# Spreading the expert gates in one pass of 40 groups instead of two passes, and starting the gathered sums inside it

## What was changed

All 128 first keys are done for a group at once: 40 groups, beside tiles 84 to 123 of the U pass. A gate matmul writes 128 columns instead of 64, a weighing 512 instead of 256 columns. The first keys of a group are compared and multiplied by the gates in four `tensor_scalar` instructions instead of two `tensor_tensor`. Tiles 84 to 127 are not computed yet when the pass begins: ScalarE fills their places in `W` with ones, the gates are multiplied into these, the Gelu of such a tile goes into one of four buffers (`fresh`), and VectorE multiplies it in when the tile is there (`blend`). The key scores, the lists and the exponentials come some tiles earlier. The sums begin at group 35 of the pass.

```diff
-    SCORES_AT, LISTS_AT, EXP_AT, HITS_AT = (12, 40), 82, (60, 80), (88, 4)
+    SCORES_AT, LISTS_AT, EXP_AT, HITS_AT = (12, 38), 78, (56, 75), 84
+    LATE, GELU_AT, SUMS_AT = 84, HITS_AT + 34, 35
...
-            if n == FREE_SCR:
+            if n == LATE:
                 a.wait_ge(lists_kept, 1)
+                fn(W[:, LATE:KEYS, :], ones[:, 0:1].unsqueeze(2).broadcast_to([P, KEYS - LATE, ND]),
+                   ACT.Copy).then_inc(ones_set, 1)
+            if n == GELU_AT:
+                a.wait_ge(act_ready, 1)
+                fn(act, act, ACT.Gelu).then_inc(gelu_ready, 1)
             a.wait_ge(used[r], PEER.used0 + i + 1)
-            fn(W[:, n, :], PS[:, n % 3, 0:ND], ACT.Gelu).then_inc(emptied[n % 3], 1)
-        a.wait_ge(act_ready, 1)
-        fn(act, act, ACT.Gelu).then_inc(gelu_ready, 1)
+            if n < LATE:
+                fn(W[:, n, :], PS[:, n % 3, 0:ND], ACT.Gelu).then_inc(emptied[n % 3], 1)
+            else:
+                if n >= LATE + 4:
+                    a.wait_ge(fresh_used, n - LATE - 3)
+                fn(fresh[:, n % 4, :], PS[:, n % 3, 0:ND], ACT.Gelu).then_inc(emptied[n % 3], 1)
...
-                last = mm(PS[:, 5 + g % 2, 64 * q:64 * q + 64], hits2[g % 2][:, q, :], hits1[g % 2][:, q // 2, q % 2, :],
+                last = mm(PS[:, 5 + g % 2, P * q:P * (q + 1)], hits2[g % 2][:, q, :], hits1[g % 2][:, q, :],
                           start=True, stop=True)
...
         for n in range(KEYS):
             r, i = dense_slot(V0 + n)
-            if 0 <= n - HITS_AT[1] < GROUPS:
-                spread_gates(GROUPS + n - HITS_AT[1])
-            if n == KEYS // 2:
-                pe.wait_ge(w_ready, 2 * GROUPS)
+            if n == LATE:
+                pe.wait_ge(fresh_used, KEYS - LATE)
...
-            quad = hits1[b]
-            own(v.tensor_tensor(quad, iota[:, 64 * half:64 * half + 64]...
-            v.tensor_tensor(quad, quad, lists[:, 2, t0:t0 + 4]..., ALU.mult).then_inc(hits_ready, 1)
+            for q in range(4):
+                last = v.tensor_scalar(hits1[b][:, q, :], iota, lists[:, 0, t0 + q:t0 + q + 1],
+                                       lists[:, 2, t0 + q:t0 + q + 1], ALU.is_equal, ALU.mult)
+            last.then_inc(hits_ready, 1)
...
+            if g:
+                dve.wait_ge(fresh_used, min(g, GROUPS - 2))
+            at = W[:, :, t0:t0 + 4]
+            v.tensor_tensor(at, at, PS[:, 5 + g % 2, :].rearrange("p (q i) -> p i q", q=4),
                             ALU.mult).then_inc(w_ready, 1)
+        def blend(n):
+            dve.wait_ge(emptied[n % 3], FILLS_U[n % 3] + n // 3 + 2)
+            dve.wait_ge(w_ready, n - LATE + 1 if n - LATE < GROUPS - 2 else GROUPS)
+            v.tensor_tensor(W[:, n, :], W[:, n, :], fresh[:, n % 4, :], ALU.mult).then_inc(fresh_used, 1)
...
-        kept_keys(KEYS // 2)
+        kept_keys(LATE)
         for g in range(GROUPS):
             find_hits(g)
-            if 104 + g < P:
-                expert_products(104 + g, 105 + g)
-            if 104 + g == P - 1:
+            if g >= 2:
+                blend(LATE + g - 2)
+            if 99 + g < P:
+                expert_products(99 + g, 100 + g)
+            if 99 + g == P - 1:
                 dve.wait_ge(used[gather_slot(P - 1)[0]], PEER.used0 + gather_slot(P - 1)[1] + 1)
                 dve.sem_inc(act_ready, 1)
+                own(v.memset(h2n, 0.0))
+            if g == SUMS_AT:
+                dve.wait_ge(gelu_ready, 1)
+                own(v.tensor_tensor(act, gate0, act, ALU.mult))
+            if g >= SUMS_AT:
+                expert_sums(g - SUMS_AT, g - SUMS_AT + 1)
+            if g == 1:
+                dve.wait_ge(ones_set, 1)
             if g:
                 weigh(g - 1)
         weigh(GROUPS - 1)
-        kept_keys(KEYS)
-        for g in range(GROUPS, 2 * GROUPS):
-            find_hits(g)
-            expert_sums(g - GROUPS, g - GROUPS + 1)
-            if g > GROUPS:
-                weigh(g - 1)
-        weigh(2 * GROUPS - 1)
-        expert_sums(GROUPS, P)
+        for n in range(LATE + GROUPS - 2, KEYS):
+            blend(n)
+            expert_sums(GROUPS - SUMS_AT + n - (LATE + GROUPS - 2), GROUPS - SUMS_AT + n - (LATE + GROUPS - 2) + 1)
+        expert_sums(GROUPS - SUMS_AT + KEYS - (LATE + GROUPS - 2), P)
```

More of the change, by code:

```diff
@@ L185, in build @@
     small = big[:, 18432:20480]
-    FREE_Q, FREE_SCR = 9728 // ND, 16384 // ND
+    FREE_Q = 9728 // ND
     h2n = vF[:, 0:D]
@@ L190, in build @@
     e1d, e2d, gate1, e1s, e2s = (cst[:, C_NTRI + n * P:C_NTRI + (n + 1) * P] for n in range(5))
+    fresh = cst[:, C_NTRI:C_NTRI + 4 * ND].rearrange("p (n t) -> p n t", n=4)
     v16 = small[:, 0:256].rearrange("p (k n) -> p k n", n=TOPK)
@@ L204, in build @@
     hits2 = [hT[:, 4 * n:4 * n + 4, 0:P] for n in range(2)]
-    hits1 = [hT[:, 8 + 2 * n:10 + 2 * n, 0:P].rearrange("p a (c i) -> p a c i", c=2) for n in range(2)]
+    hits1 = [hT[:, 8 + 4 * n:12 + 4 * n, 0:P] for n in range(2)]
     spreads = [hT[:, n, P:2 * P] for n in range(3)]
@@ L245, in build @@
         "gates_ready", "lists_done", "lists_kept", "hits_ready", "gw_done", "w_ready"))
+    ones_set, fresh_used = map(sem, ("ones_set", "fresh_used"))
     sums_ready, folded, fvar_ready, froot_ready, spread_ready, fcopy_ready, quarter_ready = map(sem, (
@@ L966, in _ @@
                 turn_lists()
-            if 0 <= n - HITS_AT[0] < GROUPS:
-                spread_gates(n - HITS_AT[0])
+            if 0 <= n - HITS_AT < GROUPS:
+                spread_gates(n - HITS_AT)
             pe.wait_ge(emptied[bank], fills[bank] + 1)
@@ L1388, in find_hits @@
         def find_hits(g):
-            half, t0, b = g // GROUPS, 4 * (g % GROUPS), g % 2
+            t0, b = 4 * g, g % 2
             if g >= 2:
@@ L1394, in find_hits @@
                             lists[:, 1, t0:t0 + 4].unsqueeze(2).broadcast_to([P, 4, P]), ALU.is_equal)
-            quad = hits1[b]
[L1396 to L1401, removed]
+            for q in range(4):
+                last = v.tensor_scalar(hits1[b][:, q, :], iota, lists[:, 0, t0 + q:t0 + q + 1],
+                                       lists[:, 2, t0 + q:t0 + q + 1], ALU.is_equal, ALU.mult)
+            last.then_inc(hits_ready, 1)
         def weigh(g):
-            half, t0 = g // GROUPS, 4 * (g % GROUPS)
+            t0 = 4 * g
             dve.wait_ge(gw_done, g + 1)
-            at = W[:, 64 * half:64 * half + 64, t0:t0 + 4]
-            v.tensor_tensor(at, at, PS[:, 5 + g % 2, 0:256].rearrange("p (q i) -> p i q", q=4),
+            if g:
+                dve.wait_ge(fresh_used, min(g, GROUPS - 2))
+            at = W[:, :, t0:t0 + 4]
+            v.tensor_tensor(at, at, PS[:, 5 + g % 2, :].rearrange("p (q i) -> p i q", q=4),
                             ALU.mult).then_inc(w_ready, 1)
+        def blend(n):
+            dve.wait_ge(emptied[n % 3], FILLS_U[n % 3] + n // 3 + 2)
+            dve.wait_ge(w_ready, n - LATE + 1 if n - LATE < GROUPS - 2 else GROUPS)
+            v.tensor_tensor(W[:, n, :], W[:, n, :], fresh[:, n % 4, :], ALU.mult).then_inc(fresh_used, 1)
         def kept_keys(count):
@@ L1440, in _ @@
             pass
-        spread(expert_products, 28, 52, [choose(0, 5, 8)] * 7)
-        spread(expert_products, 52, 76, [choose(1)] * 7)
-        spread(expert_products, 76, 98, [choose(2)] * 7)
+        spread(expert_products, 28, 50, [choose(0, 5, 8)] * 7)
+        spread(expert_products, 50, 72, [choose(1)] * 7)
+        spread(expert_products, 72, 93, [choose(2)] * 7)
         gates(0)
         gates(1)
-        expert_products(98, 102)
+        expert_products(93, 97)
         gates(2)
         dve.sem_inc(gates_ready, 1)
-        expert_products(102, 104)
+        expert_products(97, 99)
         dve.wait_ge(lists_done, 1)
@@ L1467, in _ @@
         weigh(GROUPS - 1)
-        own(v.memset(h2n, 0.0))
-        dve.wait_ge(gelu_ready, 1)
-        own(v.tensor_tensor(act, gate0, act, ALU.mult))
-        kept_keys(KEYS)
-        for g in range(GROUPS, 2 * GROUPS):
-            find_hits(g)
-            expert_sums(g - GROUPS, g - GROUPS + 1)
-            if g > GROUPS:
-                weigh(g - 1)
-        weigh(2 * GROUPS - 1)
-        expert_sums(GROUPS, P)
+        for n in range(LATE + GROUPS - 2, KEYS):
+            blend(n)
+            expert_sums(GROUPS - SUMS_AT + n - (LATE + GROUPS - 2), GROUPS - SUMS_AT + n - (LATE + GROUPS - 2) + 1)
+        expert_sums(GROUPS - SUMS_AT + KEYS - (LATE + GROUPS - 2), P)
         r, i = gather_slot(2 * P - 1)
```

## The program it belongs to

```python
top, sel = lax.top_k(cand, PEER_TOPK)
eidx = jnp.take_along_axis(cidx, sel, axis=-1)        # first key * 128 + second key
gate = jax.nn.softmax(top, axis=-1)
act = jax.nn.gelu(jnp.einsum('td,thkd->thk', hb, u_tab[eidx]), approximate=False)
wts = (gate * act).astype(hb.dtype)
return jnp.einsum('thk,thkd->td', wts, v_tab[eidx])
```

## The kernel as it stood

| what | value |
|---|---|
| time, median of 3 | 2209.49 us (2205.14 to 2209.78) |
| time of the profiled execution | 2211.82 us |
| its span | 2210.0 us |
| PE busy | 2047.2 us (93%) |
| VectorE busy | 1018.5 us (46%) |
| ScalarE busy | 144.7 us (7%) |
| GpSimd busy | 421.7 us (19%) |
| DMA | 784.66 MB, mean 355 GB/s |
| chain that ended last | PE 59%, DMA 32%, VectorE 4% |

### Profiler output for the unedited kernel

The page is one execution under the profiler, slowest core; times in us unless marked ns, Lnnn a source line. Parts: engine busy times, 40 slices in busy tenths (PEclk is TensorE's granted clock), DMA queues, the critical chain, the costliest instruction groups (busy, mean ns, idle before and its releaser), DMA issues.

```text
span 2210.0 us, 28195 instructions
## 1 busy us (share of the span) xinstructions
PE 2047.2 (93%) x11647; PEld 1358.6 (61%) x11647; DVE 1018.5 (46%) x1689; ACT 144.7 (7%) x346; POOL 421.7 (19%) x393
## 2 busy tenths in 40 slices
PE   5799999984998899999999999999999999999995
PEld 0266677752665477998989999997444433333333
DVE  0302000020002368767888847733777644444445
ACT  1100001020001200000001010000000000000001
POOL 0000232363000033222323311100111221111110
PEclk6899999997999899999999999999999999999998
DMA  9955697999563789999999999956999999999995
GB/s 390 421 213 228 237 379 314 387 353 378 211 240 159 321 347 402 421 421 420 416 421 420 420 386 395 401 209 247 370 380 378 365 422 422 421 421 421 421 421 200
DMA packets 123107, 784.66 MB, mean 355 GB/s; under 512 B 15408, under 2 KB 19632, under 8 KB 36480
## 3 DMA queue, kind: packets, MB, share of 16 engines
q1 hardware_dynamic: 67568, 447.37, 51.0%
q0 software_dynamic: 55440, 335.86, 37.3%
HBM read 777.90 MB, written 5.28 MB: 354 GB/s over the span
## 4 chain that ended last, share of the span: by engine, by line
PE 59%; DMA 32%; DVE 4%; POOL 2%; issue 2%; ACT 0%; SPq 0%; DVEq 0%; POOLq 0%; ACTq 0%
PE PS L677 22%; PE PS L973 17%; DMA ring<-peer_v,uidx 16%; DMA ring<-u_tiles 10%; PE PS L989 7%; DMA ring<-w_ada 4%; PE PS L951 3%; PE PS L603 3%; DVE big L1385 2%; POOL ring L361 2%; PE PS L992 2%; DMA ring<-cache_v,pg_i 1%; PE PS L703 1%; DMA ring<-cache_k,pg_i 1%; PE PS L898 1%
## 5 line engine op out<-in xcount | busy, mean ns | idle before, releaser
L973 PE MATMUL PS<-hT,ring 128*128 128x160 f32 x4096 | 578.9, 301 | 24.2 <-DMA ring<-u_tiles 24.1
L973 PEld LDWEIGHTS PS<-hT,ring 128*128 128x128 f32 x4096 | 559.2, 190 | 35.9 <-issue 35.6
L989 PE MATMUL PS<-ring,big 128*128 128x512 f32 x1024 | 471.7, 603 | 21.0 <-DMA ring<-peer_v 20.5
L1385 DVE SCALAR_TENSOR_TENSOR big<-ring,big 128x2048 f32<-128x2048 f32 x128 | 300.7, 2349 | 215.1 <-DMA ring<-peer_v,uidx 214.5
L677 PE MATMUL PS<-hT,ring 128*128 128x288 f32 x1536 | 381.8, 408 | 0.0
L989 PEld LDWEIGHTS PS<-ring,big 128*128 128x128 f32 x1024 | 184.2, 190 | 282.7 <-issue 197.3
L677 PEld LDWEIGHTS PS<-hT,ring 128*128 128x128 f32 x1536 | 289.0, 190 | 100.0 <-issue 23.0
L1374 DVE SCALAR_TENSOR_TENSOR ring<-ring,big 128x2048 f32<-128x2048 f32 x128 | 291.5, 2290 | 113.2 <-DMA ring<-peer_u,uidx 111.4
L384 POOL DMA_INDIRECT ring<-peer_u,uidx x128 | 173.3, 1354 | 713.8 <-DVE ring L1374 441.4
L384 POOL DMA_INDIRECT ring<-peer_v,uidx x128 | 124.6, 974 | 635.0 <-DVE big L1385 611.3
L992 PE MATMUL PS<-ring,big 128*32 128x512 f32 x1024 | 136.4, 605 | 0.0
(11 more groups left out here) (261 smaller groups left out, 1017.7 us busy)
## 6 DMA issues: line engine op xcount, KB each, us to landing
ring<-u_tiles SPq DMA_DIRECT2D x128, 1024.0 KB, 13.3
ring<-peer_v SPq DMA_DIRECT2D x128, 1024.0 KB, 14.9
ring<-w_ada SPq DMA_DIRECT2D x96, 1024.0 KB, 12.5
ring<-w_in SPq DMA_DIRECT2D x32, 1024.0 KB, 5.5
ring<-w_out SPq DMA_DIRECT2D x16, 1024.0 KB, 4.8
ring<-w_pq SPq DMA_DIRECT2D x16, 1024.0 KB, 9.0
xT<-x_t SPq DMA_DIRECT2D x1, 2304.0 KB, 26.9
kv_out<-big SPq DMA_DIRECT2D x1, 2304.0 KB, 11.1
```

What stands on the lines that cost most here:

```text
L973: last = mm(PS[:, bank, 0:ND], ring[:, r, P * k:P * (k + 1)], hT[:, k, P:NT], start=(k == 0), stop=(k == KC - 1))
L989: mm(PS[:, j, :], W[:, n, 0:P], ring[:, r, 512 * j:512 * (j + 1)], start=(n == 0), stop=(n == KEYS - 1), skip_group_check=True)
L1385: v.scalar_tensor_tensor(h2n, ring[:, r, :], act[:, n:n + 1], h2n, ALU.mult, ALU.add).then_inc(used[r], 1)
```

## Forecast, written ahead of the run

TensorE was taken to bound the last third of the U pass and the first third of the V pass. The terms: 2209.5 - 21 - 6 - 5 + 3 = about 2180 us, with 2164 to 2196 eight times in ten.

## Measured

The kernel now needs 1.1% less time.

The changed kernel takes 2181.49 us (median of 4 runs, 2180.34 to 2189.93) against 2207.31 us before (4 runs, 2202.29 to 2209.78): ratio 0.9885, 95% interval 0.9864 to 0.9907, or 25.8 us less. The profiled execution of the changed kernel is the longest of its four, 2189.93 us with a span of 2188.1 us. Its U pass began 4.9 us later than in the trace of before (889.5 against 884.6 us), in a part of the program that the change does not touch; in four further traces with the changed U pass it began at 882.0 to 885.9 us.

The account below looks back on a forecast made before the run.

Parts of the forecast that it names:

- The term that carried the sum: V pass: 40 groups of gates removed from TensorE's path, 40 x 0.53 = 21 us less.
- The sums moved ahead: End of V pass: about 15 tiles have no gather beside them, 4.5 to 4.7 us instead of 4.97, saving 5 to 7.
- the former gap: Around 1450 to 1500 us, no gather issued before, DMA share 0.57; gathers there let DMA run on, 5 us less.
- The U pass: It ends about where it did, plus 2 to 4 us for first hits waiting until tile 83 is kept.
- four plain tiles: U pass: groups start four tiles earlier and leave four tiles without a group behind them, so its end hardly moves.
- VectorE as the new bound: U pass groups: VectorE falls behind TensorE, 6.2 us a group instead of 5.24, 38 us more, near 2218 us; slower 0.06.
- The gate matmuls of 128 columns: U pass: wider gate matmuls cost TensorE what the narrow ones did, the number of weight loads being unchanged.
- the 11 us for the sums: Gathered sums moved earlier: 6 us less for V tiles without gathers, 5 us less for DMA running on around 1450 to 1500.

## Afterwards

### Why the prediction was right

**The main cause.** The kernel gained 25.8 us mainly because TensorE no longer multiplies 40 groups of gates beside V tiles 4 to 43. In that stretch TensorE was full before, at 5.52 us a tile with its group; without the group a tile takes 4.63 us, or 4.97 us where it waits for a load that shares DMA with a gather. The V pass shrank from 653.4 to 631.7 us. With the gate matmuls alone put back on TensorE, where no engine waits for them, the V pass came to 646.5 us and the kernel to 2199.74 us, though DMA ran at its full 421 GB/s beside them: 18.2 us of the gain were gone. The rest went with the order of the gathered sums. With all sums in addition behind the U pass the time was 2203.37 us, and with the first sums also tied one to a group, as before the change, the V pass was 654.3 us and the time 2208.24 us, that of the kernel before (ratio 0.9999, interval 0.9988 to 1.001). The order of the sums cost this much only beside the gate matmuls; without them, all sums behind the U pass made the V pass 0.9 us longer.

**The term that carried the sum: right.** It was forecast that 40 tiles fall from 5.5 to 4.97 us, 21 us in all. The pace of 4.97 was taken from a stretch later in the V pass of the kernel before, where a gather ran beside every tile. It was right to put that pace in, and not the 4.63 us of TensorE alone: 40 x 0.89 = 35.6 us of matmuls went, but TensorE's waits for V tiles rose by 14.2 us (listed idle time 20.5 to 31.8 us, 69 to 110 waits, and 0.07 us of lost overlap for each), so 21.4 remain. The page on the whole span does not show that the bound has changed hands, since PE is 93% busy before and 92% after; the windows do, where around 1600 us DMA went from 381 to 421 GB/s and TensorE from 50.0 to 47.1 busy us in 50. The Trainium skill (Trainium Kernel Development and Optimization, Best Practices) says that the distance to the roofline is not to be judged by matmul busy time. The trace agrees: in a stretch that DMA paces, TensorE is still 94% busy.

**The sums moved ahead: over-rated.** It was forecast that about 15 V tiles at the end would have no gather beside them, worth 5 to 7 us, and that gathers in the former gap would bring 5 us more. 10 sums did run before the V pass, and some 49 us at the end (2107.7 to 2156.6) had no gather: 10 tiles, not 15. But with all sums put behind the U pass again, the V pass grew by only 0.9 us, and the time from 2181.49 to 2185.24 us, within the spread of the runs. The step counted the tiles that wait for nothing at the end and left out those elsewhere: with late sums there is less gather traffic at the start, and the first 15 V tiles run without a wait, with early ones the first 8. 112 tiles waited with late sums, 110 with early ones. The kernel before, too, had 15 such tiles, just behind its groups. The 5 us for the gap were in addition the same gathers counted a second time.

**The U pass: the wait came as forecast, the length did not.** It was forecast that the U pass ends about where it did, plus 2 to 4 us for the first group's hits, which must wait until tile 83 is kept. TensorE did stand still for 2.25 us there, and its next 8 gate matmuls took 2.07 us instead of 1.05, at a granted clock of 0.50 (1.2 GHz). Yet the U pass of the traces became 3.2 us shorter, not longer (638.6 to 635.4 us, and 634.7 to 635.2 us in four further traces with this pass). The forecast moved four plain tiles from ahead of the groups to behind them at the same price; ahead they were paced by DMA at 4.97 us, behind they took 4.38 us, where a tile with a group takes 5.24. That alone does not pay for the wait and the low clock: at the end of tile 83, before its first group, the changed kernel was already 3.9 us ahead (403.9 us from the first U matmul against 407.8). Why it was, no run shows. Nor is it sure that the time gained by it: with this U pass kept, but the gate matmuls and the sums of the V pass put back as before the change, the time was that of the kernel before.

**VectorE as the new bound: rightly rejected.** A time near 2218 us was given for the case that VectorE falls behind TensorE at 6.2 us a group. It needed 4.77 us of 5.24 in a group with a product and waited 0.47 us there for ScalarE; the forecast had 5.2. The gate matmuls of 128 columns cost TensorE what those of 64 did, as assumed: the period stayed at 5.24 us.

**The sum.** 2180 us forecast, 2181.49 measured. The main term was right as it stood; 10 of the 11 us for the sums did not come, and by the traces the U pass (-3.2 instead of +3) and the end of the program (33.4 to 31.5 us, for which nothing was forecast) made up for most of it. The forecast also started from 2209.5 us, where the kernel before took 2207.31 us beside the changed one: about 29 us of gain were forecast and 25.8 measured. So that the number lies within 2 us is in part luck.

### What to carry to other kernels

Work moved from a stage where an engine is full into one where that engine is just as full (here 40 groups were in the U pass anyway) gains only as far as one wide piece costs less there than two narrow ones; here a group of 8 matmuls of 128 columns took 1.05 us, and one with 64 columns 1.00. Price the stage that loses the work at the pace of the next limit in line, not at the pace of the engine that was freed: of 35.6 us removed, 14.2 went to waits for DMA. And where two streams share one DMA limit, starting the second one earlier moves the waits from one end of the stage to the other, and is counted as a gain only after the waiting tiles have been counted at both ends.

### What the runs showed of the hardware

After a pause of 2.25 us TensorE's clock was lower in four of the five traces that have this pause, and not in the fifth. In the changed kernel, the windows around the pause:

```profile
1293.00:1296.00 3.00, 0.75 (x5) 0.51 (x4) 2.17 (x6) 2.61 (x2) 0.00 (x0) 0.92 0.53 161
1296.00:1298.00 2.00, 2.00 (x10) 2.00 (x10) 2.00 (x3) 2.00 (x1) 0.00 (x0) 0.50 0.82 344
1298.00:1300.00 2.00, 2.00 (x13) 2.00 (x13) 2.00 (x6) 1.65 (x1) 0.94 (x1) 0.77 0.10 20
1300.00:1302.00 2.00, 2.00 (x17) 2.00 (x17) 2.00 (x3) 0.00 (x0) 0.14 (x1) 1.00 0.93 299
```

TensorE works without a break until 1293.35 us and again from 1295.60 us. The granted clock is 0.50 in the whole second window, the level of 1.2 GHz, and back at 2.4 GHz by 1300 us; the first group took 2.07 us and the tile behind it 5.24, where 1.05 and 4.51 are usual. In the run with all sums put behind the U pass the same pause of 2.25 us left the clock at 1.00, and the same group took 1.16 us. The Trainium skill (TensorE: Matmul & The Clock Gate, Part 1) says that the gate which follows TensorE's activity knows these two levels only; the full 0.50 of the second window agrees, and 0.77 is a mean over a window in which it rose.

Dense loads issued by SyncE and gathers issued by GpSimd shared 421 GB/s in two mixes: with the gate matmuls put back on TensorE and the sums free, sums followed each other at 4.35 to 5.0 us (1598.51 to 1621.19) and dense tiles at 5.52 us; without the gate matmuls both went at 4.97. The Trainium skill (DMA: Bandwidth & Descriptors, Issuing engines are not separate DMA queues) says that transfers of all issuing engines run on the same 16 DMA engines and interleave, and the trace agrees. So the gathers took about what the slower dense stream left: by an estimate from these numbers, 421 GB/s less 1.05 MB (128 x 2048 numbers of 4 bytes) in 5.52 us leave 4.54 us for a gather of the same size, and the sums came every 4.54 us on average from 1598.51 to 1621.19 us, and every 4.60 us from 1594.18 to 1741.38 us.
